# Index tables of ranked superblocks moved behind the first gathers and the first gate product, and unused products added between routing products

## The diff under test

The comparisons for tables 1 and 2 now wait until GpSimd has issued the first two gathers. Their products stand behind the first gate product on TensorE, and the copies of the tables, with `scratch_done` after them, behind the first superblock's gate multiplication on VectorE. Four groups of unused float32 products (26, 12, 5 and 12 of 128x128) are put on TensorE between the routing products.

```diff
--- before.py
+++ after.py
@@ -493,7 +493,7 @@
         hidT_full, hidT_done = sem("hidT_full"), sem("hidT_done")
         order_ready, ranked, scratch_done = sem("order_ready"), sem("ranked"), sem("scratch_done")
         low_ready = sem("low_ready")
-        hot_ready, tabs_done = sem("hot_ready"), sem("tabs_done")
+        hot_ready, tabs_done, two_gathered = sem("hot_ready"), sem("tabs_done"), sem("two_gathered")
         prow_in = [sem(f"prow_in{n}") for n in range(2 * NT)]
         summed = sem("summed")
         prow_used, y_out, scaled = sem("prow_used"), sem("y_out"), sem("scaled")
@@ -956,6 +956,7 @@
             full(pool, ("co", NT - 1, 1))
             gather(0)
             gather(1)
+            pool.sem_inc(two_gathered, 1)
             pool.wait_ge(tabs_done, 3)
             pool.wait_ge(order_ready, 1)
             for m in range(NSB):
@@ -1857,6 +1858,8 @@
                         in1=low[p0:p1].rearrange("p (a e) -> p a e", a=1).to_broadcast([p1 - p0, 2, NE]),
                         op0=ALU.add, op1=ALU.add)
 
+                if m:
+                    dve.wait_ge(tabs_done, m)
                 link(v.tensor_copy(low, first[:, 0:NE]))
                 if m == 0:
                     table(0, 0, 64)
@@ -1884,15 +1887,13 @@
             link(v.tensor_tensor(atcap[0:NE], at_rank[0:NE], caprank[0:NE], ALU.mult))
             link(v.tensor_reduce(capc[0:NE], atcap[0:NE], AX.X, ALU.add))
             v.tensor_scalar(capB[0:NE], ones[0:NE], capc[0:NE], None, ALU.mult).then_inc(ranked, 1)
-            spread(1)
             bank = full(dve, "order")
             v.tensor_copy(ctl[:, 1 + 2 * LIST:1 + 2 * LIST + NE], bank[0:1, 0:NE]).then_inc(order_ready, 1)
             bank = full(dve, "caps")
             v.tensor_copy(capr, bank[:, 0:NE])
-            tabled(1)
+            dve.wait_ge(two_gathered, 1)
+            spread(1)
             spread(2)
-            tabled(2)
-            v.tensor_copy(belowf, rankf[0]).then_inc(scratch_done, 1)
 
             def late_slots():
 
@@ -1970,6 +1971,10 @@
                 if m >= 1:
                     block_dve_hT(m - 1, (m - 1) % 2)
                 block_dve(m, m % 2)
+                if m == 0:
+                    tabled(1)
+                    tabled(2)
+                    v.tensor_copy(belowf, rankf[0]).then_inc(scratch_done, 1)
                 if m + 1 < NSB:
                     block_dve_T(m + 1, (m + 1) % 2)
                 if m >= 1:
@@ -2418,7 +2423,14 @@
             h2_T(NT - 1)
             done("route", route(NT - 1))
 
-
+            def filler(times):
+
+                b = place[("hT", 2, NT - 1, 1)][0]
+                for _ in range(times):
+                    t.matmul(ps[:, b, 0:P], ones[:, :], ones[:, :], start=True, stop=True)
+
+
+            filler(26)
             pe.wait_ge(route_dve, 4)
             bank = claim("rank")
             t.matmul(bank[:, 0:NT * NE], before_h[:, :], both.rearrange("p t e -> p (t e)"), start=True, stop=False)
@@ -2450,7 +2462,9 @@
             for i in range(NT):
                 last = t.matmul(bank[0:NE, 0:NE], ones_h[:, 0:NE], both[:, i, :], start=(i == 0), stop=(i == NT - 1))
             done("counts", last)
+            filler(12)
             first(0)
+            filler(5)
             pe.wait_ge(ranked, 1)
             bank = claim("order")
             last = t.matmul(bank[0:1, 0:NE], ecol[0:NE], at_rank[0:NE], start=True, stop=True)
@@ -2459,9 +2473,7 @@
             bank = claim("caps")
             last = t.matmul(bank[:, 0:NE], capB[0:NE], ident[0:NE, 0:NE], start=True, stop=True)
             done("caps", last)
-            first(1)
-            first(2)
-
+            filler(12)
             def late_base():
 
                 pe.wait_ge(counts_in, 1)
@@ -2543,6 +2555,9 @@
             block_T(0, 0, 0)
             for m in range(NSB):
                 block_gu(m)
+                if m == 0:
+                    first(1)
+                    first(2)
                 if m >= 1:
                     block_hT(m - 1, (m - 1) % 2)
                 if m + 1 < NSB:
```

## The computation

```python
g_logits = (t @ w_rg) + b_rg                       # 4 groups, top 1
e_logits = einsum('td,gde->tge', t, w_re) + b_re   # 8 experts in the group, top 2
top_v, top_i = lax.top_k(e_logits_of_group, 2)
top_w = softmax(top_v) * p_grp
for e in range(32):
    he = silu(t @ w_gate[e]) * (t @ w_up[e])       # 1024 -> 256
    y = y + comb[:, e:e + 1] * (he @ w_down[e])    # 256 -> 1024
h = layer_norm(alpha * h + y)
```

## Where the time went without the edit

| what | us |
|---|---|
| median of 3 runs | 1013.28 |
| the runs | 1012.24 to 1017.99 |
| the profiled execution: its own time | 1015.46 |
| the profiled execution: its span | 1013.7 |

### Profiler output for the unedited kernel

How to read it: one execution, slowest core, us unless ns; L and a number is a source line. 1 busy time by engine, 2 the same in 40 slices (tenths; PEclk the granted TensorE clock), 3 DMA queues, 4 the chain that set the end, 5 groups by cost and what they waited for, 6 DMA issues and landing times.

```text
span 1013.7 us, 10168 instructions
## 1 busy us (share of the span) xinstructions
PE 912.5 (90%) x3362; PEld 473.3 (47%) x3362; DVE 537.6 (53%) x834; ACT 230.6 (23%) x578; POOL 312.4 (31%) x344
## 2 busy tenths in 40 slices
PE   8999999899979999999999999958999998999800
PEld 7555466344534444445567445544444443444300
DVE  5999999975823398736146554363321111111166
ACT  6220423243573212010014202131111111111111
POOL 6920043534544233300014313122111121122146
PEclk9999999999989999999999999967999998999955
DMA  9410301412030003020050314175999999998462
GB/s 340 142 42 1 124 1 33 134 30 54 1 124 1 1 13 133 22 83 1 1 207 1 115 51 166 63 310 197 421 417 411 422 422 393 357 413 339 146 262 113
DMA packets 45029, 164.91 MB, mean 163 GB/s; under 512 B 7472, under 2 KB 12976, under 8 KB 32688
## 3 DMA queue, kind: packets, MB, share of 16 engines
q1 hardware_dynamic: 38640, 151.65, 38.9%
q0 software_dynamic: 6336, 12.60, 3.3%
HBM read 156.69 MB, written 18.02 MB: 172 GB/s over the span
## 4 chain that ended last, share of the span: by engine, by line
PE 69%; DVE 18%; issue 4%; POOL 3%; DMA 2%; SPq 2%; ACT 2%; POOLq 0%; DVEq 0%; ACTq 0%
DVE cat L1345 12%; PE ps L2510 9%; PE ps L2539 8%; PE ps L2341 7%; PE ps L2513 7%; PE ps L2276 5%; PE ps L2380 5%; PE ps L2314 5%; PE ps L2209 4%; PE ps L2225 3%; PE ps L2039 3%; PE ps L2150 2%; PE ps L2487 2%; PE ps L2198 2%; PE ps L2186 2%
## 5 line engine op out<-in xcount | busy, mean ns | idle before, releaser
L1345 DVE SCALAR_TENSOR_TENSOR cat<-early,cpar,cat 128x798 f32<-128x798 f32 (+2 forms) x150 | 144.1, 961 | 4.9
L861 POOL TENSOR_SCALAR hT<-hT,rinv 128x512 f32<-128x512 f32 (+1 forms) x48 | 69.0, 1449 | 84.8 <-DVE rinv L1467 84.8
L2039 PE MATMUL ps<-ring,hT 128*128 128x512 f32 (+1 forms) x256 | 92.1, 520 | 0.0
L2039 PE MATMUL ps<-hT,ring 128*128 128x256 f32 (+1 forms) x256 | 84.6, 493 | 1.6 <-ACT hT L1031 1.6
L927 POOL DMA_INDIRECT pair_rows<-hT,sidx x22 | 22.2, 1010 | 193.2 <-DVE hT L1966 193.2
L1956 DVE COPY memx<-ps 128x256 f32<-128x256 f32 x22 | 9.3, 424 | 131.2 <-PE ps L2522 131.2
L2039 PEld LDWEIGHTS ps<-ring,hT 128*128 128x128 f32 x256 | 48.8, 192 | 39.9 <-issue 37.5
L2039 PEld LDWEIGHTS ps<-hT,ring 128*128 128x128 f32 x256 | 49.4, 194 | 35.3 <-issue 29.7
L868 POOL TENSOR_SCALAR memx<-memx,rinv 128x256 f32<-128x256 f32 x24 | 23.1, 969 | 128.7 <-DVE rinv L1423 128.7
L2539 PE MATMUL ps<-ring,memx 128*64 128x512 f32 (+1 forms) x144 | 60.6, 616 | 1.0 <-DVE memx L1956 0.7
L720 POOL TENSOR_SCALAR lnt<-mv 128x1 f32<-128x1 f32 x28 | 14.2, 507 | 153.0 <-DVE mv L748 152.0
(11 more groups left out here) (343 smaller groups left out, 1758.2 us busy)
## 6 DMA issues: line engine op xcount, KB each, us to landing
ring<-w_down SPq DMA_DIRECT2D x16, 1024.0 KB, 15.2
early<-w_gate SPq DMA_DIRECT2D x12, 1024.0 KB, 8.5
early<-w_up SPq DMA_DIRECT2D x12, 1024.0 KB, 13.0
ring<-w_gate SPq DMA_DIRECT2D x10, 1024.0 KB, 12.5
ring<-w_up SPq DMA_DIRECT2D x10, 1024.0 KB, 16.2
scr<-w_down SPq DMA_DIRECT2D x8, 1024.0 KB, 14.2
cat<-w_down SPq DMA_DIRECT2D x8, 1024.0 KB, 14.2
scr<-w_gate SPq DMA_DIRECT2D x5, 1024.0 KB, 9.6
```

The lines of the kernel that those rows point to most:

```text
L861: g.tensor_scalar(sprob[u % 4][:, 0:width], sprob[u % 4][:, 0:width], rinv[:, u % 4:u % 4 + 1], None, ALU.mult).then_inc(prob_ready, 1)
L1345: ins = v.scalar_tensor_tensor(out=out, in0=src, scalar=cpar[:, c, k:k + 1], in1=out, op0=ALU.mult, op1=ALU.add)
L2039: last = t.matmul(out_of(bank), lhs(k), rhs(k), start=(k == 0), stop=(k == KC - 1))
```

## Expected

The weight stream was taken to bound the kernel up to the load awaited at 845.77, TensorE behind it. Sooner restart and slot 5's 5.0 us gave 2.8 us late, plus 1.2 for the third gather: 1013.3 + 4.0 = 1017.3 us, range 1010.5 to 1020.5.

## On the chip

Run time stayed within half a per cent, up by 0.35%.

| | kernel before | kernel after |
|---|---|---|
| median of 20 runs, us | 1013.15 | 1016.76 |
| the profiled execution: its own time | 1015.46 | 1015.82 |
| the profiled execution: its span | 1013.7 | 1014.1 |

The ratio of after to before is 1.0035, with a 95% interval from 1.0022 to 1.0049: the change costs 3.6 us, a third of a per cent. One thing has to be kept in mind when the traces are compared. The traces tell which term moved; the size of the loss comes from the medians. One of the 20 executions of the kernel before took 1969.88 us; the ratio leaves it out, and the median hardly moves with it.

A forecast was written before the change was run, and what follows sets the result against it.

The forecast's parts named there:

- The stream, not TensorE, sets the pace up to 845 us: From about 704 us to the down load awaited at 845.77, the full weight stream sets the time; TensorE only behind it.
- Slot 5's load: Issued at 689.44 before, it waits for scratch_done, about 700.3; its 2.1 MB add 5.0 us to the full stream.
- The sooner restart of the stream: Behind the first gate product, the full weight stream starts moving near 701.65 us against 703.85 before.
- The third gather's rows: The third gather's 0.5 MB also falls into the full weight stream and costs 1.2 us.
- The first gathers: First gather 1 us instead of 3.12, second issued near 686.5 instead of 689.1, first gate product from 691.05 instead of 691.55.
- TensorE waits longer for it, and the rest of the kernel follows unchanged: The load awaited at 845.77 comes 4.0 us later, and the kernel's end moves by the same 4.0 us.

The follow-up runs named there:

- the move alone: The changed kernel with all four groups of unused products taken out, leaving only the move of the tables: 1019.34 us, ratio 1.0059.

## Afterwards

### Why the prediction was right

The main cause of the loss: the load of weight slot 5, 2.1 MB, used to move in a lull of the weight stream, and the change pushes it into the part where the stream is full (about 420 GB/s) up to about 850 us. Put off alone in the kernel before, by one wait, it takes the time from 1013.08 to 1016.54 us. Put back into the lull of the changed kernel, with all else of the change kept, it takes the time back to 1013.12 us. Between the traces of the changed kernel and of that last one, the down load for which TensorE waits near 845 us moved by 4.79 us. The forecast, a loss of 4.0 us within half a per cent, rested on this load; measured were 3.6 us.

**The stream, not TensorE, sets the pace up to 845 us: right.** The forecast said that a sooner first gate product would not pay, because TensorE waited 4.54 us for a load later on. The product ended 3.0 us sooner (698.4 instead of 701.4), and the kernel became 3.6 us slower.

**Slot 5's load: right in place and about right in size.** It was forecast to be issued at 700.3 and was issued at 700.29, with two small errors against each other (the first gate product ended at 698.4 and not at 698, and what stands between took 1.9 us and not 2.3). The cost of its bytes in the full stream was put at 5.0 us. Two pairs of traces bear on it. With the load put back into the lull, the awaited load came 4.79 us sooner, 0.27 of it from the stream's start, which leaves 4.52. With the load alone put off in the kernel before, the stream started 2.64 us sooner (699.86 against 702.50) and the awaited load still came 2.59 us later, which gives 5.23. Neither is the bytes alone, since the stream was not equally full in all of them.

**The sooner restart of the stream: right.** It was put at 2.2 us. The first load of the full stream was issued at 700.29 instead of 702.50, 2.21 us sooner.

**The third gather's rows: over-sized.** They were put at 1.2 us in the full stream. With slot 5's load in the lull, the stream restarted 2.48 us sooner than in the kernel before (700.02 against 702.50) and the awaited load came 1.73 us sooner, so 0.75 us are left for all other work added to the full stream. The awaited load of the changed kernel came 3.06 us later than before, where the forecast had 4.0. The terms 4.52 - 2.21 + 0.75 give the same 3.06, but they are taken from the same three traces and cannot fail to: this is no second check.

**The first gathers: right by two errors that cancel.** The forecast had the second gather done at 686.5 us and the first gate product started at 691.05. The second gather was done only at 688.90 (687.22 + 1.68), 2.4 us later than forecast, yet the product started at 691.31. The first error is in the gathers. The first of them started 1.61 us later than before (684.87 against 683.26). Some 1.0 us of this is a price of the unused products that the forecast left out: the 26 of them took 8.55 us, up to 678.2, and the rank product, whose input was there by 675.8, started at 678.05; from this input to the gather's start it took 9.08 us, and 8.05 with the move alone. The first gather took 1.31 us, near the forecast 1 us, against 3.12 beside the comparisons before; the second took 1.68. The Trainium skill, "SBUF — State Buffer", section "SBUF: two separate sides", says that VectorE and GpSimd share a pair of ports under an exclusive lock, which a VectorE instruction with two inputs in SBUF holds against a GpSimd instruction that reads SBUF. The comparisons have two such inputs and the gather reads its indices there; the 3.12 us beside the comparisons and the 1.31 us without them agree. The second error goes the other way: the comparisons did not wait for the end of the second gather. VectorE was released at 687.04, while that gather's own row starts only at 687.22. So the comparisons began only half a microsecond behind the forecast time, in spite of the late gather, and ran beside it.

Without any unused product the first gate product started at 689.83 and took 9.48 us; with them it started at 691.31 and took 7.09 us. It ended 0.9 us sooner.

**"TensorE waits longer for it, and the rest of the kernel follows unchanged": wrong.** The forecast added the 4.0 us of the awaited load to the end of the kernel. TensorE did not wait longer at that load. It had waited 2.51 and 2.37 us at two earlier loads, came there later and waited 1.78 us instead of 4.54. After 4.54 us of waiting the clock had fallen and the next product took 6.15 us; after 1.78 us it stayed up and the product took 3.65. So the profiled pair keeps 0.56 of the 3.06 us. With slot 5's load in the lull the wait was 3.95 us long and the product took 5.35. With that load alone put off in the kernel before, TensorE waited 3.13 us at an earlier load and 4.51 us at this one, and the product took 5.13. The forecast of 1017.3 us came within 0.6 us of the median of 1016.76 with a sum that had 4.0 us at the awaited load, where the traces have 3.06, and a last step that they do not bear out. That part of the agreement is luck.

**What stays open.** The medians differ by 3.6 us and the two profiled executions by 0.4. The profiled execution of the kernel before took 2.3 us more than its median, at a mean granted clock of 0.948. Of 34 other executions of that kernel five had 0.948 and took 1015.0 to 1018.9 us, and seventeen had 0.953 and took 1011.6 to 1014.4 us. A mean that is 0.005 higher over 1013 us is, as an estimate, about 10 us less at the low level. Where in the kernel the typical run of before keeps its clock up was not traced, so it is not shown that all of the 3.6 us go through the awaited load, nor whether a typical run loses the 2.50 us of clock behind it. That slot 5's load causes them is shown by the two runs that moved it alone.

### What to carry to other kernels

Work that frees a buffer is part of the load that waits for the buffer. Before such work is moved behind a long product, ask which transfer stands behind its semaphore, what stands behind that transfer in the same queue, and whether the transfer falls out of an idle stretch of the stream into a full one; here putting off 2.1 MB alone cost 3.5 us of the kernel's time, and moving them back into the lull took the 3.6 us of the change away. And a lull has its own traffic: with a large load put 1 us behind a small gather the gather took 7.03 us to land instead of 3.63, so that the load had to be held until the rows had come.

### What the runs showed of the hardware

- A gather of 128 rows took 3.63 us from issue to landing with the stream idle, and 7.03 us with 2.1 MB of weights issued 1 us behind it. The Trainium skill, "DMA: Bandwidth & Descriptors", section "SWDGE vs HWDGE vs iDMA", says that each DMA engine goes round-robin between the queues of GpSimd's and of the other engines' transfers; a small gather slowed by a load that was issued later agrees with that, and would not agree with one queue served in order. In the full stream a gather of the changed kernel took 8.87 us.
- A wait can cost more than its length, and its length alone does not tell how much. At the awaited load the product took 3.65 us behind a wait of 1.78 us. Behind a wait of 2.70 us (slot 5's load issued near 687) it took 5.17 us, and behind waits of 3.95 to 4.54 us in the other runs 5.13 to 6.19 us, because it began at the low clock. But in the changed kernel a wait of 2.51 us was followed by a product at full clock (3.65 us), and the next wait, of only 2.37 us, by one that took 5.37 us instead of 3.67, at a granted clock of 0.72 from 752 to 758. Rows of the chain of waits, of the changed kernel and then of the kernel before at the same product:

```profile
735.58 2.51 issue
738.09 3.65 PE ps L2551 x16
...
749.92 2.37 issue
752.29 5.37 PE ps L2551 x8
```

```profile
747.81 0.35 issue
748.16 3.67 PE ps L2539 x8
```

  So three shorter waits were not cheaper than one long one: with what the clock cost behind them they came to 8.4 us (6.66 + 1.70), against 7.4 before (4.89 + 2.50).
- Unused products early in the routing did not keep the clock up to the product for which they were meant. With all four groups TensorE was busy 3.74 of the 4.00 us from 685 to 689 and the granted clock stayed at 1.00; without the last group, with the tables' own small products in its place, it was busy 2.00 of 4.00 us, the clock fell to a mean of 0.80 in this stretch and 0.50 in the next, and the first gate product took 9.90 us instead of 7.09.
